# A ring of weights three experts deep, and down-projections of 80 and 96 rows split into 64 rows in array halves and the rest in array quarters

## The chip, the cores and the metric

One core of a Trainium2 chip runs the whole program. The metric is the device time of one execution in microseconds (us), as the median of several runs; the trace is of one further execution, taken by the hardware profiler.

## What is computed

One layer of a decoder over 1024 prompt tokens and 64 sample tokens (1088 in all), all in float32: a dense mixer, then a mixture of experts. Cut to what matters here:

```
x = x + concat(ya, yb) @ w_out                     # the dense mixer's output
h2 = rmsnorm(x, norm2_g)
eidx, gates = hier_route(h2, ...)                  # each token picks 2 of 32 experts
h = silu(xb @ w1[e]) * (xb @ w3[e])                # xb: the rows of h2 that picked expert e
out = h @ w2[e]                                    # w1, w3: 1024 x 512, w2: 512 x 1024
x = x + sum over the token's two experts of gate * out
y = rmsnorm(x, normf_g)
```

The weights of an expert are 6 MiB, those of all 32 are 192 MiB, and each is read once.

## The kernel before

**Dense stage.** Nine tiles of 128 tokens (the last of 64) pass through a software pipeline (`pipeline`, `step`). SP (the queue of SyncE, which issues the plain transfers) stores each finished tile twice in `store_h2`: the residual row `x2` and the normed row `h2`. POOL (GpSimd) scatters each token's number into a table by expert (`place_tile`).

**Expert stage.** The experts are 32 *blocks* b. A block has a cap m, the number of rows it computes (96, 80 or 64, by how many tokens its expert got). FIRST and FIRST + 1, the last two experts by number, come first, with a fixed cap of 96. The other 30 are sorted by their counts, and pairs (`block_pair`, s = 0 or 1) take one big and one small expert: `CLASSES` gives pairs 1 to 6 caps of 96 and 64, pairs 7 to 10 caps of 80 and 64, pairs 11 to 15 caps of 80 and 80. Pairs of one class run in one loop (`pairs`, `Fori`).

Of a block, each engine does this:

- SP loads its weights in six chunks of 1 MiB: c = 0 to 3 are w1 and w3, c = 4 and 5 are w2. A chunk stands in one of 12 places of the tile `big`; a place is loaded anew once PE has counted up `used` for it (`load_weights`). So the ring is two experts deep.
- POOL fetches the rows of the block after next by an indirect transfer into `xg` (`fetch`), the block's gates into `gslot`, and, once the outputs `ys` are there, adds them to `x3_rows` in memory by an indirect transfer (`scatter_add`).
- PE (TensorE) does the up-projections (line 1251) with the weights stationary in halves of the array (64 columns) and m rows moving; then turns the next block's rows (eight transposes, line 1097); then does the down-projection (line 1272) with the hidden rows stationary and 512 columns of w2 moving. A down-projection of 64 rows uses the two halves of the array at once, one for each half of the output columns; one of 80 or 96 rows takes the whole array for 512 columns and then again for the other 512.
- ACT (ScalarE) takes silu of the first up-projection and writes the outputs times the gates from PSUM to `ys` (with DVE taking half of them when m is 64); DVE (VectorE) multiplies the two up-projections and takes the turned rows. In block 0 DVE then also runs `plan_overflow`, 22 small operations.

A float32 matmul is two instructions for weights and two for the product in the trace. PSUM is the tile `ps` with eight banks; the down-projection's output stands in banks 5 and 6, and PE waits for the outputs of the block before to be read (`y_ready`) before it writes there.

After the last block, SP reads `x3_rows` back, ACT and DVE norm it, and SP stores the result (some 35 us, nothing of it changed).

## Time and profile before

| | before |
|---|---|
| time, median of 3 runs | 987.46 us (986.7 to 987.93) |
| the profiled execution's own time | 985.68 us |
| its span, first to last instruction | 983.5 us |
| PE busy | 901.1 us, 92% of the span |
| mean granted TensorE clock | 0.969 of full speed |
| transfers | 258.45 MB, of it 19.30 MB by the queue of POOL |

The profile's times count from the first instruction. Busy time of PE is the time in which at least one product runs; the ends of products are modelled, so steps are better measured from start to start. The share of the transfers is that of the 16 engines that move data, taken over a stretch; it reads 1.02 where packets overlap a little.

### The profile page before, as it was taken

What the parts mean: (1) busy time and instruction counts of PE and PEld (TensorE: products, weight loads), DVE (VectorE), ACT (ScalarE), POOL (GpSimd) and SP (SyncE); (2) the same over time, 40 slices, a digit from 0 to 9 for tenths busy, and PEclk for the clock granted to TensorE, in tenths of its full rate; (3) what the DMA queues carried; (4) which work ended last, traced back from release to release, by engine and by line L of the source; (5) the groups of instructions that cost most, each with busy time, mean ns of one, the idle gap of its engine ahead of it and who ended that gap; (6) DMA issues with size and microseconds to landing.
All of it is one profiled execution on the core that took longest, in us unless ns stands there. A gap on an engine that the chain in (4) does not pass through costs nothing. (4 is left out here: it accounts for less than half of the span.)

```text
span 983.5 us, 24999 instructions
## 1 busy us (share of the span) xinstructions
PE 901.1 (92%) x10538; PEld 590.9 (60%) x10538; DVE 257.3 (26%) x772; ACT 109.9 (11%) x173; POOL 154.2 (16%) x235
## 2 busy tenths in 40 slices
PE   5999999999999994899999999998899899999950
PEld 2545545454554562867786778665757667686630
DVE  1444453634545266240101011010010100001006
ACT  0210210101111012000010000000000010010104
POOL 1000100000000001212231313221312213122110
PEclk9999999999999997799999999999999999999985
DMA  9770110101001026599999999999999999999938
GB/s 346 287 271 1 44 43 0 43 0 43 21 21 43 3 68 265 195 403 400 393 393 402 400 400 393 404 391 411 394 406 407 396 405 391 407 401 395 402 97 330
DMA packets 57412, 258.45 MB, mean 263 GB/s; under 512 B 10808, under 2 KB 11888, under 8 KB 40340
## 3 DMA queue, kind: packets, MB, share of 16 engines
q1 hardware_dynamic: 47932, 238.58, 60.0%
q0 software_dynamic: 9248, 19.30, 7.9%
q8 instruction: 30, 0.49, 0.2%
q14 instruction: 10, 0.08, 0.0%
q10 hardware_dynamic: 192, 0.00, 0.0%
HBM read 240.86 MB, written 24.98 MB: 270 GB/s over the span
## 5 line engine op out<-in xcount | busy, mean ns | idle before, releaser
L1251 PEld LDWEIGHTS ps<-hT,big 128*64 128x64 f32 x8192 | 294.0, 138 | 45.0 <-issue 29.1
L1251 PE MATMUL ps<-hT,big 128*64 128x80 f32 (+2 forms) x8192 | 305.0, 234 | 14.3 <-DMA big<-in_exp_w 7.2
L1272 PE MATMUL ps<-big,poolT 128*80 128x512 f32 (+2 forms) x512 | 192.4, 595 | 5.7 <-DMA big<-in_exp_w 4.9
L1148 PE MATMUL ps<-big,hT 128*128 128x512 f32 x384 | 169.8, 602 | 2.4 <-DVE hT L803 1.4
L1272 PEld LDWEIGHTS ps<-big,poolT 128*80 128x80 f32 (+2 forms) x512 | 63.3, 149 | 111.0 <-issue 99.6
L1148 PEld LDWEIGHTS ps<-big,hT 128*128 128x128 f32 x384 | 73.4, 193 | 93.4 <-issue 89.8
L1045 DVE TENSOR_TENSOR poolT<-u,ps 128x320 f32<-128x320 f32 (+2 forms) x32 | 15.5, 484 | 416.9 <-PE ps L1251 416.9
L573 POOL DMA_INDIRECT x_rows<-xn,sidx x32 | 47.2, 1477 | 347.1 <-ACT xn L744 251.5
L550 POOL DMA_INDIRECT slot_table<-ids,dest x18 | 18.8, 1046 | 305.7 <-DVE dest L860 302.6
L1205 PE MATMUL ps<-big,yT 128*128 128x512 f32 x128 | 56.4, 593 | 0.9 <-DVE yT L930 0.9
L1221 PE MATMUL ps<-big,yT 128*128 128x512 f32 x128 | 57.0, 598 | 0.0
L744 ACT ACTIVATE xn<-ps,gslot 80x1024 f32<-80x1024 f32 (+1 forms) x22 | 24.4, 1111 | 282.3 <-PE ps L1272 282.3
L1205 PEld LDWEIGHTS ps<-big,yT 128*128 128x128 f32 x128 | 23.7, 190 | 28.0 <-issue 28.0
L1221 PEld LDWEIGHTS ps<-big,yT 128*128 128x128 f32 x128 | 23.7, 190 | 27.6 <-issue 27.3
L563 POOL DMA_INDIRECT xg<-h_rows,gidx x31 | 32.7, 1055 | 25.1 <-POOL gidx L596 25.1
L1097 PE MATMUL ps<-ident,xg 128*128 128x128 f32 x248 | 36.1, 288 | 0.5 <-issue 0.5
L568 POOL DMA_INDIRECT gslot<-gate_rows,pidx x32 | 32.4, 1011 | 21.4 <-POOL sidx L616 14.1
L962 DVE TENSOR_TENSOR hT<-ps,g2t 128x768 f32<-128x768 f32 (+1 forms) x32 | 28.0, 875 | 26.2 <-PE ps L1097 17.7
L1097 PE MATMUL ps<-ident,xn 128*128 128x128 f32 (+1 forms) x144 | 21.3, 297 | 12.9 <-DVE xn L798 8.1
L1097 PEld LDWEIGHTS ps<-ident,xg 128*128 128x128 f32 x248 | 30.2, 194 | 3.4 <-issue 0.6
L735 ACT ACTIVATE u<-ps 128x320 f32<-128x320 f32 (+2 forms) x32 | 13.9, 434 | 127.7 <-PE ps L1251 127.7
L1097 PEld LDWEIGHTS ps<-ident,xn 128*128 128x128 f32 (+1 forms) x144 | 18.6, 195 | 14.2 <-issue 9.3
(179 smaller groups left out, 491.8 us busy)
## 6 DMA issues: line engine op xcount, KB each, us to landing
big<-in_exp_w SPq DMA_DIRECT2D x192, 1024.0 KB
big<-in_w_in SPq DMA_DIRECT2D x4, 1536.0 KB, 12.1
big<-in_w_out SPq DMA_DIRECT2D x2, 2048.0 KB, 15.0
x_rows<-xres SPq DMA_DIRECT2D x8, 512.0 KB
h_rows<-xn SPq DMA_DIRECT2D x8, 512.0 KB, 2.7
big<-x_rows SPq DMA_DIRECT2D x8, 512.0 KB, 6.5
out_y_prompt<-big SPq DMA_DIRECT2D x8, 512.0 KB, 3.4
xres<-in_x_prompt SPq DMA_DIRECT2D x1, 3072.0 KB, 11.5
```

What stands on the lines that cost most here:

```text
L550: pool.indirect_dma_start(slot_table, bass.IndirectOffsetOnAxis(ap=dest[0:m, j, c:c + 1], axis=0), ids[0:m, j, c, :], None, bounds_check=N ...
L563: pool.indirect_dma_start(dst, None, h2_rows, bass.IndirectOffsetOnAxis(ap=idx.bitcast(U32), axis=0), bounds_check=last_token, oob_is_err= ...
L568: pool.indirect_dma_start(dst, None, gate_rows, bass.IndirectOffsetOnAxis(ap=idx.bitcast(U32), axis=0), bounds_check=last_pair, oob_is_err ...
L573: pool.indirect_dma_start(x3_rows, bass.IndirectOffsetOnAxis(ap=idx.bitcast(U32), axis=0), src, None, bounds_check=last_row, oob_is_err=Tr ...
L744: act.activation(ys[s][0:m, :], ps[0:m, 5:7, :].rearrange("p a n -> p (a n)"), ACT.Copy, scale=gslot[s][0:m, 0:1]).then_inc(y_ready, 1)
L962: dve.tensor_tensor(xT[:, :, 0:ways * i].rearrange("p k (w i) -> p k w i", i=i), wide.rearrange("p k (i w) -> p k w i", w=WAYS)[:, :, 0:wa ...
L1097: last = pe.transpose(ps[:, bank + c // 4, (c % 4) * P:(c % 4) * P + m], xs[:, c, :], ident[0:m, 0:m])
L1148: last = pe.matmul(ps[0:m, bank, :], hT[:, k, 0:m], win[:, k, part * AW:(part + 1) * AW], start=(k == 0), stop=(k == KD - 1))
L1205: last = pe.matmul(ps[0:m, 6, :], yT[:, k, 0:m], wout[:, k, 0:512], start=(k == 0), stop=(k == KD - 1))
L1221: last = pe.matmul(ps[0:m, 7, :], yT[:, k, 0:m], wout[:, k, 512:D], start=(k == 0), stop=(k == KD - 1))
L1251: last = pe.matmul(out[c * w:(c + 1) * w, j, 0:m], up_weights(n)[:, k, j * P + c * w:j * P + (c + 1) * w], xT[:, 4 * half + k, 0:m], start ...
L1272: last = pe.matmul(ps[first:first + m, 5 + cols, :], hhT[:, 2 * half + k, 0:m], down_weights(n)[:, k, cols * 512:(cols + 1) * 512], start= ...
```

## The change

1. The ring has 18 places (`SETS = 3`). To make room, `xres`, `yT`, `vg`, `p`, `ya` and `ptail` of the dense stage now lie in places 12 to 17, and `load_over_x` loads chunks 12 to 15 (of the third expert) while the dense stage runs, each as soon as two residual tiles are stored. Chunks 16 and 17 follow right after it.
2. Three experts are taken first with a cap of 96; the other 29 are sorted and taken big and small in turn. In all 9 blocks have a cap of 96, 13 of 80 and 10 of 64 (before 8, 14 and 10).
3. A down-projection of more than 64 rows takes rows 0 to 63 in halves (banks 5 and 6), and its other 16 or 32 rows in quarters of the array (32 columns each, 256 output columns each, bank 7). ACT and DVE write the outputs of all blocks half and half, with two further small operations each where m is over 64.
4. All loops over blocks are written out: 32 blocks in a row on each engine.
5. ACT instead of SP issues the loads of `spread` and `tabs` and the store of the gates, so that SP waits only for the first gather before it goes on with chunks 6 to 9.

```diff
-FIRST = NE - 2
-CLASSES = ((1, 7, (96, 64)), (7, 11, (80, 64)), (11, 16, (80, 80)))
+SETS = 3
+FIRST = NE - SETS
+SORTED_CAPS = (96,) * 6 + (80,) * 13 + (64,) * 10
+TURNS = [at for big in range(FIRST // 2) for at in (big, FIRST - 1 - big)] + [FIRST // 2]
+CAPS = [CAP] * SETS + [SORTED_CAPS[at] for at in TURNS]
...
-        big = sb("big", [P, 2 * CH * CHW])
+        big = sb("big", [P, SETS * CH * CHW])
...
+            def load_over_x(i):
+                sp.wait_ge(x2_stored, 16 * i)
+                n = 2 * CH + i // 2 - 1
+                sp.dma_start(chunk_dst(n, n % CH), chunk_src(FIRST + n // CH, n % CH)).then_inc(chunk_in[n], 16)
+
-            with sp.Fori(0, LAST - 1) as i:
+            for i in range(LAST - 1):
                 store_h2(i)
+                if i % 2 == 1:
+                    load_over_x(i + 1)
...
-            sp.wait_ge(table_stored, 16 * 2 * LAST)
-            sp.wait_ge(table_late, 16 * 2)
-            for w in range(WAYS):
-                sp.dma_start(spread[w:P:WAYS, :, :].rearrange("p e c -> p (e c)"),
...
-            sp.wait_ge(gate_step, 4)
-            sp.dma_start(gate_rows.rearrange("(p c) o -> p (c o)", p=P),
-                         gates.rearrange("p j c -> p (j c)")).then_inc(gates_stored, 16)
-            for s in range(2):
-                sp.wait_ge(rows_in[s], 16)
+            sp.wait_ge(rows_in[0], 16)
             sp.wait_ge(out_b, NT)
             for n in range(CH, 10):
                 load_chunk(FIRST + 1, n)
+            sp.wait_ge(x2_stored, 16 * NT)
+            load_chunk(FIRST + 2, 16)
...
+            load_chunk(FIRST + 2, 17)
             sp.wait_ge(order_ready, 1)
-            with sp.Fori(1, NE // 2) as h:
-                load_weights(h)
+            for b in range(SETS, NE):
+                at = TURNS[b - SETS]
+                turn = sp.value_load(order[0:1, at:at + 1], min_val=0, max_val=NE - 1)
+                for c in range(CH):
+                    sp.wait_ge(used, CH * (b - SETS) + c + 1)
+                    load_chunk(turn, CH * (b % SETS) + c)
...
+                if m > NS:
+                    for q in range(2):
+                        act.activation(ys[s][NS:m, 256 * q:256 * q + 256], ps[QUARTER * q:QUARTER * q + m - NS, 7, 0:256],
+                                       ACT.Copy, scale=gslot[s][NS:m, 0:1])
+                act.activation(ys[s][0:NS, 0:512], ps[0:NS, 5, :], ACT.Copy,
+                               scale=gslot[s][0:NS, 0:1]).then_inc(y_ready, 1)
...
+                if b > 0:
+                    pe.wait_ge(y_ready, b)
+                    pe.wait_ge(y_half_ready, b)
+                pe.wait_ge(hhT_ready, b + 1)
+                for half in range(2):
+                    n = first_chunk + 4 + half
+                    pe.wait_ge(chunk_in[n], turn_of)
+                    for k in range(2):
+                        for cols in range(2):
+                            last = pe.matmul(ps[NS * cols:NS * cols + NS, 5 + cols, :], hhT[:, 2 * half + k, 0:NS],
+                                             down_weights(n)[:, k, cols * 512:(cols + 1) * 512],
+                                             start=(half + k == 0), stop=(half + k == 2), skip_group_check=True)
+                        for q in range(4) if m > NS else ():
+                            last = pe.matmul(ps[QUARTER * q:QUARTER * q + m - NS, 7, 0:256], hhT[:, 2 * half + k, NS:m],
+                                             down_weights(n)[:, k, q * 256:(q + 1) * 256],
+                                             start=(half + k == 0), stop=(half + k == 2), skip_group_check=True)
+                    last.then_inc(used, 1)
```

On PE, one block with a cap of 96 read as follows before (`hT` holds the turned rows, `poolT` the hidden rows, `xg` the rows of the next block; a float32 matmul counts once here):

```order
L1251 MATMUL ps<-hT,big 64x96 x128
L1097 MATMUL ps<-ident,xg 128x128 x8
L1272 MATMUL ps<-big,poolT 96x512 x8
L1251 MATMUL ps<-hT,big 64x96 x128
L1097 MATMUL ps<-ident,xg 128x128 x8
L1272 MATMUL ps<-big,poolT 96x512 x8
```

and reads as follows now, followed by a block with a cap of 64:

```order
L1237 MATMUL ps<-hT,big 64x96 x128
L1083 MATMUL ps<-ident,xg 128x128 x8
L1258 MATMUL ps<-big,poolT 64x512 x2
L1262 MATMUL ps<-big,poolT 32x256 x4
L1258 MATMUL ps<-big,poolT 64x512 x2
L1262 MATMUL ps<-big,poolT 32x256 x4
L1258 MATMUL ps<-big,poolT 64x512 x2
L1262 MATMUL ps<-big,poolT 32x256 x4
L1258 MATMUL ps<-big,poolT 64x512 x2
L1262 MATMUL ps<-big,poolT 32x256 x4
L1237 MATMUL ps<-hT,big 64x64 x128
L1083 MATMUL ps<-ident,xg 128x128 x8
```

So eight matmuls of 512 columns became eight of 512 columns in halves and sixteen of 256 columns in quarters, and halves and quarters alternate four times in a block.

On SP, from the last tile of the dense stage to the first chunks that go by the sorted order, the rows before were (`x_rows` and `h_rows` are the two stores of a tile, `in_exp_w` the weights):

```order
L450 DMA big<-in_exp_w 128x2048 x4
L450 DMA big<-in_exp_w 128x2x1024 x2
L431 DMA x_rows<-xres 64x1024
L434 DMA h_rows<-xn 64x1024
L472 DMA spread<-slot_table 32x64 x4
L475 DMA tabs<-slot_table 96x64
L478 DMA gate_rows<-gates 128x18
L457 DMA big<-in_exp_w 128x2048 x4
```

and are now, with the seventh and eighth tile ahead of them:

```order
L410 DMA h_rows<-xn 128x1024
L416 DMA big<-in_exp_w 128x2048
L428 DMA out_pool_s<-big 8x512 x8
L431 DMA out_v_s<-v 64x512
L434 DMA big<-in_exp_w 128x2048 x4
L434 DMA big<-in_exp_w 128x2x1024 x2
L407 DMA x_rows<-big 64x1024
L410 DMA h_rows<-xn 64x1024
L441 DMA big<-in_exp_w 128x2048 x4
L441 DMA big<-in_exp_w 128x2x1024 x2
L456 TENSOR_LOAD state
```

Line 416 is one of the four chunks that now load during the dense stage; the three small transfers between the last store and chunks 6 to 9 are gone from this queue, and chunks 16 and 17 (the x2 row of line 441) go out before the sorted order is read.

## Rows read from the trace of the kernel before

**Rows 1.** Stretches: from:to, length, busy of five engines (count), clock, transfers' share, GB/s

```profile
60.00:360.00 300.00, 299.83 (x1250) 161.93 (x1250) 141.62 (x491) 36.71 (x65) 15.19 (x15) 1.00 0.09 34
...
397.00:407.00 10.00, 8.95 (x85) 8.37 (x84) 2.86 (x11) 0.00 (x0) 1.23 (x2) 0.53 0.23 52
407.00:630.00 223.00, 220.55 (x3844) 168.79 (x3842) 31.93 (x58) 18.54 (x27) 55.42 (x83) 1.00 1.02 397
630.00:790.00 160.00, 145.92 (x2537) 102.59 (x2536) 16.11 (x24) 11.58 (x18) 36.27 (x54) 1.00 1.02 402
790.00:930.00 140.00, 137.76 (x2242) 98.94 (x2240) 11.57 (x16) 12.39 (x16) 30.97 (x46) 1.00 1.02 400
930.00:947.00 17.00, 16.30 (x274) 11.32 (x272) 1.19 (x3) 1.55 (x2) 2.77 (x4) 1.00 0.49 172
```

**Rows 2.** PE in order of time: start, length, what, xcount [idle before]

```profile
569.87 10.73 PE L1251 MATMUL ps<-hT,big 128*64 128x96 f32 x256
580.53 1.16 PE L1097 MATMUL ps<-ident,xg 128*128 128x128 f32 x8
581.53 7.03 PE L1272 MATMUL ps<-big,poolT 128*96 128x512 f32 x16
588.49 8.78 PE L1251 MATMUL ps<-hT,big 128*64 128x64 f32 x256
597.20 1.16 PE L1097 MATMUL ps<-ident,xg 128*128 128x128 f32 x8
598.29 3.65 PE L1272 MATMUL ps<-big,poolT 128*64 128x512 f32 x16
601.77 5.45 PE L1251 MATMUL ps<-hT,big 128*64 128x96 f32 x128
...
860.54 9.28 PE L1251 MATMUL ps<-hT,big 128*64 128x80 f32 x256
```

**Rows 3.** PE in order of time, in the stretch 630 to 790

```profile
700.31 1.94 PE L1272 MATMUL ps<-big,poolT 128*64 128x512 f32 x8 [1.07 <-DMA big<-in_exp_w]
```

**Rows 4.** PE and SP's queue in order of time, between the two stages

```profile
395.20 1.97 PE L1280 MATMUL ps<-ident,xg 128*128 128x128 f32 x8 [4.27 <-DMA xg<-h_rows,oidx]
...
401.94 4.97 PE L1251 MATMUL ps<-hT,big 128*64 128x96 f32 x64 [1.05 <-DVE hT L962]
...
404.09 0.35 SPq L478 DMA_DIRECT2D gate_rows<-gates  x1
405.31 26.45 SPq L457 DMA_DIRECT2D big<-in_exp_w  x13
```

**Rows 5.** Queues: packets, MB, time of their packets as a share of 16 engines' span

```profile
q0 software_dynamic: 9248, 19.30, 7.9%
q8 instruction: 30, 0.49, 0.2%
```

**Rows 6.** The last block's down-projection, PE in order of time

```profile
940.38 7.07 PE L1272 MATMUL ps<-big,poolT 128*80 128x512 f32 x16 [0.69 <-issue]
```

**Rows 7.** Small matmuls of the dense stage's last tile, PE in order of time

```profile
362.39 0.33 PE L1171 MATMUL ps<-band_s,p 64*64 64x64 f32 x4
362.65 0.34 PE L1171 MATMUL ps<-band_state,state 120*64 120x64 f32 x4
```

**Rows 8.** A block in a loop's first turn, PE in order of time

```profile
469.09 0.69 PE L1251 MATMUL ps<-hT,big 128*64 128x64 f32 x16 [0.80 <-issue]
```

**Rows 9.** DVE in order of time: first and last of the 22 operations of `plan_overflow`

```profile
417.12 0.16 DVE L1007 CAST state<-state 1x32 f32<-1x32 int32 x1
...
427.82 0.21 DVE L1037 TENSOR_SCALAR state<-state 1x36 int32<-1x36 int32 x1
```

**Rows 10.** POOL and ACT in order of time, around one block of 64 rows

```profile
590.73 1.49 POOL L573 DMA_INDIRECT x_rows<-xn,sidx  x1 [10.49 <-ACT xn L744]
...
603.47 0.68 ACT L741 ACTIVATE xn<-ps,gslot 64x512 f32<-64x512 f32 x1 [10.22 <-DMA gslot<-gate_rows,pidx]
605.11 1.47 POOL L573 DMA_INDIRECT x_rows<-xn,sidx  x1 [8.84 <-DVE xn L1052]
```

More of the change, by code:

```diff
@@ L64, in reached @@
         eng.wait_ge(sem, n)
-def not_first(h, s=0):
-    return not (isinstance(h, int) and h == 0) or s > 0
 def build(nc, x_prompt, x_sample, state_pool, norm1_g, w_in, a_norm_g, a_norm_b, ws_sht, bs_th,
@@ L279, in build @@
         xq_made = sem("xq_made")
-        chunk_in = [sem(f"chunk_in{c}") for c in range(2 * CH)]
+        chunk_in = [sem(f"chunk_in{c}") for c in range(SETS * CH)]
         used = sem("used")
@@ L526, in _ @@
             pool.memset(caps[:, FIRST:NE], float(NE * CAP)).then_inc(caps_set, 1)
-            for lo, hi, (big_cap, small_cap) in CLASSES:
-                pool.memset(caps[:, lo - 1:hi - 1], float(NE * big_cap)).then_inc(caps_set, 1)
-                pool.memset(caps[:, NE - 1 - hi:NE - 1 - lo], float(NE * small_cap)).then_inc(caps_set, 1)
+            for cap in sorted(set(SORTED_CAPS)):
+                lo, n = SORTED_CAPS.index(cap), SORTED_CAPS.count(cap)
+                pool.memset(caps[:, lo:lo + n], float(NE * cap)).then_inc(caps_set, 1)
             pool.wait_ge(in_small, 16 * len(small))
@@ L634, in _ @@
             pool.wait_ge(order_ready, 1)
-            pairs(pool, block_pair)
+            for b, m in enumerate(CAPS):
+                run_block(b, m)
             for s in range(2):
@@ L747, in _ @@
-            pairs(act, block_pair)
+            act.wait_ge(table_late, 16 * 2)
+            for w in range(WAYS):
+                act.dma_start(spread[w:P:WAYS, :, :].rearrange("p e c -> p (e c)"),
+                              slot_table.rearrange("(r e) c -> r (e c)", e=NE)[w * P // WAYS:(w + 1) * P // WAYS, :])\
+                    .then_inc(spread_in, 16)
+            act.dma_start(tabs.rearrange("p e c -> p (e c)")[0:CAP, :],
+                          slot_table.rearrange("(r e) c -> r (e c)", e=NE)[0:CAP, :]).then_inc(tabs_in, 16)
@@ L749, in _ @@
+            for b, m in enumerate(CAPS):
+                run_block(b, m)
             over = act.value_load(plan[0:1, 2 * MAXO:2 * MAXO + 1], min_val=0, max_val=MAXO)
@@ L994, in _ @@
             dve.tensor_scalar(order, key_int[:, 0, :], NE - 1, None, ALU.bitwise_and).then_inc(order_ready, 1)
-            own, end, one = blk[:, 0, :], blk[:, 1, :], blk[:, 2, :]
+            owned, end, one = blk[:, 0, :], blk[:, 1, :], blk[:, 2, :]
             begin, ahead = blk[:, 3, :], key_row[:, 2, :]
@@ new lines, in run_block @@
+            def run_block(b, m):
+                h, s = b // 2, b % 2
+                turn_of, first_chunk = 16 * (b // SETS) + 16, CH * (b % SETS)
+                pe.wait_ge(xgT_ready, b + 1)
+                if b > 0:
+                    pe.wait_ge(hhT_ready, b)
+                for part, out in enumerate((up1, up3)):
+                    for half in range(2):
+                        n = first_chunk + 2 * part + half
+                        pe.wait_ge(chunk_in[n], turn_of)
+                        for k in range(4):
+                            for j in range(KF):
+                                for c in range(SPLIT):
+                                    w = P // SPLIT
+                                    last = pe.matmul(out[c * w:(c + 1) * w, j, 0:m],
+                                                     up_weights(n)[:, k, j * P + c * w:j * P + (c + 1) * w],
+                                                     xT[:, 4 * half + k, 0:m], start=(half + k + j == 0),
+                                                     stop=(half + k == 4), skip_group_check=True)
+                        last.then_inc(used, 1)
+                        if b == 0 and part + half == 0:
+                            pe.wait_ge(onehot_ready, 1)
+                            pe.matmul(ps[0:1, 4, 0:NE], key_own[0:FIRST, 0:1], oh[0][0:FIRST, :], start=True,
+                                      stop=True).then_inc(keys_done, 1)
+                if b + 1 < NE:
+                    pe.wait_ge(rows_in[1 - s], 16 * h + (32 if s else 16))
+                    turn(xg[1 - s], P, xgT_done)
+                if b > 0:
+                    pe.wait_ge(y_ready, b)
[3 more added lines that the diff above has]
+                    n = first_chunk + 4 + half
+                    pe.wait_ge(chunk_in[n], turn_of)
+                    for k in range(2):
[8 more added lines that the diff above has]
+                    last.then_inc(used, 1)
@@ L1287, in _ @@
             last.then_inc(xgT_done, 1)
-            pairs(pe, block_pair)
+            for b, m in enumerate(CAPS):
+                run_block(b, m)
             pe.wait_ge(plan_ready, 1)
```

222 lines of the change are left out of this document (80 added, 142 removed).

## The prediction

> **What bounds the kernel now.** I read the table of stretches first. In the dense stage PE is busy throughout and the transfers take 0.09 of their engines; from 407 to 930 PE and the transfers are both full, at 397 to 402 GB/s with a share of 1.02 [rows 1]. So in the expert stage two things compete, and the next question is which of them waits. PE in order of time shows both cases. In the pairs of 96 and 64 rows it runs without a gap [rows 2]; in the pairs of 80 and 64 it stands 14 us of 160 [rows 1], and what it waits for are weights: a down-projection of 64 rows is cut by 1.07 us in its middle [rows 3]. So the transfers set the pace over the stage as a whole, and PE, only a little quicker, lives off the stock in the ring.
>
> I check that with two sums. *Transfers:* SP goes on with chunk 6 at 405.31 [rows 4]; with some 1.2 us of latency the stream runs from 406.5. By then 8 of 192 chunks are there. 184 chunks of 1.049 MB are 192.9 MB, and the queue of POOL carries 19.3 MB [rows 5]; 212.2 MB at 400 GB/s take 530.5 us, so the stream ends at 937. The last stretch agrees: 0.49 of 17 us is 8.3 us, an end near 938.5 [rows 1]. *PE:* by starts, an up-projection takes 10.66 us (96), 9.21 (80, its length less the 0.07 by which the row of 96 runs into the next) or 8.71 (64), a turn 1.00 (1.09 ahead of halves), a down-projection 6.96 over the whole array and 3.48 in halves [rows 2]. With 8, 14 and 10 blocks the up-projections are 301.3 us, 31 turns 31.9, the down-projections 22 x 6.96 + 10 x 3.48 = 187.9: 521 us. The stage starts at 401.9 [rows 4] with the clock still at its lower level (0.53 of full until 407 [rows 1]), which makes the first 5 us worth half: 2.4 us. That would end at 925; it really ends at 940.38 + 6.96 = 947.3 [rows 6]. So PE loses 22 us in the stage, nearly all of it to weights, and ends ten behind the stream.
>
> **The ring and the early chunks.** Chunks 12 to 15 load in the dense stage, whose transfers stand at 0.09: 4 x 2.6 us among 300, hidden. SP is held some 3 us four times after a store, in a stage where it has nothing to do between tiles. That leaves 180 chunks: 188.7 + 19.3 = 208.0 MB, 520 us. The stream also starts sooner. SP now waits for the first gather alone, which is there when PE turns its rows at 395.20; before, three small transfers up to 404.09 stood between [rows 4], and the transfers idled (share 0.23 from 397 to 407 [rows 1]). Now chunks 6 to 9, 16 and 17 go out from 395.5 and flow from about 397; 6 x 2.6 us reach to 412, past the time when the sorted order frees the rest (before, the fifth and later issues of the same 13 at 405.31). So: 397 + 520.
>
> *Code.* With the loops written out, 22 more block bodies are fetched. All code of PE before, ten bodies and the dense stage, was 30 packets taking 0.2% of 983.5 us of the engines [rows 5]; 22 bodies are at most 66 such packets, 4.3 us, by proportion of bodies to the rest I take 3.5. The stream ends at 920.5; I add 1.5 us, as the share before pointed to 938.5 against a sum of 937: 922.
>
> **The down-projections.** Each of four steps is two slots in halves of 3.48 / 8 = 0.435 us, then quarters. A quarter moves 256 columns instead of 512, so a slot takes 0.217 and a step two of them, *if the four quarters run at once as the two halves do* (64 rows take half of 96 rows' time for the same columns [rows 2]). Together 3.48 + 1.74 = 5.22 us. No row shows quarters; if they run two at a time it is 3.48 + 3.48, one at a time 3.48 + 6.96. I take four at once, since the nearest row, the halves, overlaps fully.
>
> To this comes what changing between halves and quarters costs. The nearest rows: a turn lasts 0.09 us longer ahead of halves than ahead of the whole array [rows 2], and four small products that alternate between 64 and 120 rows of the array start 0.26 us apart [rows 7], where two slots of 64 columns are 2 x 0.054 (64 / 512 of 0.435). So a change costs 0.09 to 0.15 us there; I take 0.15, eight per block, 1.2 us, and 0 and 0.2 (the whole of a row of rows 7 less a slot) as the bounds. A big down-projection is then 5.22 + 1.2 = 6.4 us, from 5.2 to 6.8, against 6.96. The Trainium skill says so too and against this change: "TensorEngine Tiling (Array Packing)", Key Properties, states that changing the tiling mode, and not just the tile, drains the engine, with no figure. By that rule the eight changes are paid and a block gains 0.5 us; without it it would gain 1.7. No run here shows halves against quarters yet, so I go by the rows.
>
> *PE's sum after:* with 9, 13 and 10 blocks the up-projections are 302.7 us, the turns 31.9 less what I count as change, 31.0, the down-projections 22 x 6.4 + 34.8 = 175.6: 509.5 us, from 401.9 with the same 2.4 us of low clock to 913.8. Then gaps in fetching code: a block of 64 in a loop's first turn shows one of 0.80 us that no transfer or engine explains [rows 8]; the blocks of 96 beside it show none. Ten blocks of 64: 8 us. And in block 1: `plan_overflow` runs 10.9 us on DVE [rows 9], before from 417.1, now only after DVE has written its half of block 0 (over at some 422.5: 401.9, 2.4, 10.7, 1.0 and 6.4; then 1.9 us): 424.4 to 435.3, while the hidden rows of block 1 are due at about 433.4 (an up-projection after 422.5, and a little): 2 us. PE's own path ends at 923.8. The down-projection now waits for DVE's half of the block before too; that is written 1.5 to 2 us into an up-projection of 8.7 and more, so it costs nothing unless the gates come late.
>
> **The sum.** The stream's last chunk is there at 922. Its own half of a down-projection follows, 3.2 us: 925.2. PE's path alone would be there at 923.8. Two chains this close make each other wait now and then; 2 us: 927.2. Behind it two small writes of ACT of at most 0.68 us each [rows 10], some 0.4 more than before. PE ended at 947.3: 19.7 us less. From the profiled execution, 985.7 - 19.7 = 966. The median of the runs shown is 1.8 above that execution; I forecast **967 us**.
>
> **Rivals.**
> - *Quarters don't run four at once (slower).* At two at a time a big down-projection is 3.48 + 3.48 + 1.2 = 8.2 us, PE's path 22 x 1.8 = 39 us longer: 963, and the time 985.7 + 16 = 1002. One at a time gives 11.6 us and about 1075. It decides from the point where PE's path reaches 947.3: (947.3 - 923.8) / 22 above 6.4, that is 7.5 us. For it: no row has quarters. Against: halves overlap without loss. 0.14.
> - *Code becomes PE's bound.* A gap of 0.8 us in every block [rows 8], 26 instead of 8 us: 942, so PE decides and the time is 980. For it: 32 blocks without a loop. Against: no such gap stands between the blocks of 96, whose code is as long.
> - *The chain on POOL.* From one addition of outputs to the next are 14.4 us around a block of 64, with ACT waiting for the gates [rows 10]. Written-out blocks read two registers each, and big ones write two more pieces: at most 1.4 + 0.6, 16.4 us. 31 x 16.4 from 425 is 933, and the time 972; at 15.4 it is 902 and hidden. With the rival before it 0.16 together, 972 to 982.
> - *The changes of mode cost nothing* (the page's rule doesn't hold): PE's path ends at 897, the stream still decides, 964. It is inside the main case. If besides code costs the stream nothing, 960.
> - *The ring does nothing*, since the stream was full already: only the down-projections count, and a stream-bound stage gives them back; 985. Against it stand 10 us of idle engines before 407 and 10 us of chunks moved into an idle stage. 0.03.
>
> **How the numbers follow.** The main case, 960 to 972, has 0.67; code or POOL 0.16; no change 0.03; slower 0.14. 959 to 985 leaves out the slower case and little else. A measurement of this kernel tells about 0.2% (2 us) from no change: faster 0.83, same 0.03, slower 0.14.
>
> **What would show it.** The share of the transfers near 1.02 already from 397 instead of 407, four chunks' issues between the stores of the dense stage, and the stream over at about 922. PE in big blocks: a step of 1.6 us, the quarters of one slot starting together. More time of PE waiting for weights than before (some 10 to 15 us in all, spread over the second half), not less work in the stream. Wrong would be: down-projections of 7.5 us and more, gaps "issue" in every up-projection, a stream with holes after 412 (SP waiting for `used` with the ring full), or blocks 0 to 2 held by late rows of tokens, as `spread` now loads beside 6 MB of weights.

## The result, and the profile after

| | before | after |
|---|---|---|
| time, median | 987.67 us (4 runs, 986.7 to 987.93) | 978.56 us (4 runs, 977.38 to 979.4) |
| ratio to before | 1 | 0.9909, 95% interval 0.9891 to 0.9926 |
| span of the profiled execution | 983.5 us | 975.8 us |
| PE's last product ends at | 947.45 | 938.67 |

The kernel is 9 us faster, forecast were 20. The first view is the table of stretches of the kernel after, the same stretches as [rows 1]:

```profile
60.00:360.00 300.00, 299.80 (x1250) 161.84 (x1250) 141.06 (x490) 36.72 (x65) 16.05 (x16) 1.00 0.13 48
397.00:407.00 10.00, 8.95 (x76) 8.33 (x76) 2.64 (x11) 1.28 (x1) 0.57 (x2) 0.50 0.96 391
407.00:630.00 223.00, 214.30 (x4039) 159.50 (x4036) 44.22 (x81) 22.63 (x43) 55.22 (x82) 1.00 1.02 391
630.00:790.00 160.00, 146.53 (x2916) 106.18 (x2914) 24.04 (x40) 15.57 (x30) 41.71 (x63) 0.99 1.02 396
790.00:930.00 140.00, 135.59 (x2576) 93.24 (x2574) 23.94 (x40) 16.38 (x32) 29.76 (x44) 1.00 1.00 386
```

Two things are as forecast: the early chunks raise the share in the dense stage from 0.09 to 0.13, and the stream is full from 397 on (0.96, before 0.23). Two are not. PE stands 8.7 us of 223 between 407 and 630, where before it stood 2.5. And the bytes per second at the same share are 1.5% lower (391 for 397 and 396 for 402 GB/s).

PE in order of time, around a big and a small down-projection (start, length, what, count, idle before); it answers to [rows 2]:

```profile
538.07 1.08 PE L1258 MATMUL ps<-big,poolT 128*64 128x512 f32 x4
539.08 0.64 PE L1262 MATMUL ps<-big,poolT 128*32 128x256 f32 x8
539.64 1.08 PE L1258 MATMUL ps<-big,poolT 128*64 128x512 f32 x4
...
544.38 5.40 PE L1237 MATMUL ps<-hT,big 128*64 128x64 f32 x177
551.00 2.55 PE L1237 MATMUL ps<-hT,big 128*64 128x64 f32 x79 [1.21 <-issue]
553.48 1.16 PE L1083 MATMUL ps<-ident,xg 128*128 128x128 f32 x8
...
558.05 10.73 PE L1237 MATMUL ps<-hT,big 128*64 128x96 f32 x256
```

The big down-projection takes 544.38 - 538.07 = 6.31 us (forecast 6.4). The quarters of a step, forecast at two slots of 0.217 us and a change of mode, start 0.56 us before the halves that follow, so four run at once. Then, in the up-projection of 64 rows, PE stops for 1.21 us between two products, with its weights there: "issue", a wait for nothing that the profile shows. What PE waits for from 400 on, without its waits for DVE, and the queue that brings PE's code (line: us in all, times, longest; packets, MB, share):

```profile
PE ps L1237 <- issue: 19.9, 21, 2.7
PE ps L1083 <- issue: 2.0, 1, 2.0
PE ps L1258 <- DMA big<-in_exp_w: 1.2, 1, 1.2
PE ps L1237 <- DMA big<-in_exp_w: 1.0, 2, 0.7
PE ps L1258 <- issue: 0.6, 1, 0.6
```

```profile
q8 instruction: 83, 1.36, 0.5%
```

Before there were 30 packets of code [rows 5]. The weights are nearly never waited for any more (2.2 us); PE waits for its own instructions, 23 times and 22.5 us in all, in blocks of 64 and 80 rows. That these stops are waits for code can be read from the trace's record of the transfers: packets of code come some 7 us apart, and each of the 23 stops ends 1.25 to 1.54 us after such a packet has ended (the one at 551.00 after a packet that ended at 549.6). The blocks of 96 show no such stop. My reading, which no run tests by itself, is that a packet of 16 KB lasts them longer (256 products in 10.66 us instead of 7.6 to 9).

### The profile page after: what moved, and what is told of

Its sections match the earlier page's. It is cut to its first block and busy times, and to the rows that moved or that the text cites. A ratio compares the mean times of both kernels' runs of the same rounds, so it can differ in the third digit from the quotient of the medians.

```text
span 975.8 us, 25671 instructions
## 1 busy us (share of the span) xinstructions
PE 881.3 (90%) x11242; PEld 569.2 (58%) x11242; DVE 290.5 (30%) x838; ACT 120.9 (12%) x217; POOL 155.1 (16%) x232
## 5 line engine op out<-in xcount | busy, mean ns | idle before, releaser
L1258 PE MATMUL ps<-big,poolT 128*64 128x512 f32 x512 | 132.7, 612 | 4.4 <-DVE poolT L1025 2.6
L1258 PEld LDWEIGHTS ps<-big,poolT 128*64 128x64 f32 x512 | 28.5, 135 | 53.9 <-issue 48.1
L1191 PE MATMUL ps<-big 128*128 128x512 f32 x128 | 56.4, 593 | 0.9 <-DVE big L911 0.9
L1207 PE MATMUL ps<-big 128*128 128x512 f32 x128 | 57.0, 598 | 0.0
L1034 DVE TENSOR_TENSOR xn<-ps,gslot 16x256 f32<-16x256 f32 (+1 forms) x44 | 18.7, 425 | 124.6 <-PE ps L1262 124.3
L1262 PE MATMUL ps<-big,poolT 128*16 128x256 f32 (+1 forms) x704 | 55.5, 387 | 0.0
L1262 PEld LDWEIGHTS ps<-big,poolT 128*16 128x16 f32 (+1 forms) x704 | 12.4, 99 | 71.4 <-issue 71.4
L722 ACT ACTIVATE xn<-ps,gslot 16x256 f32<-16x256 f32 (+1 forms) x44 | 20.4, 463 | 270.4 <-PE ps L1262 270.2
L1191 PEld LDWEIGHTS ps<-big 128*128 128x128 f32 x128 | 23.7, 190 | 28.0 <-issue 28.0
L1207 PEld LDWEIGHTS ps<-big 128*128 128x128 f32 x128 | 23.7, 190 | 27.6 <-issue 27.3
L943 DVE TENSOR_TENSOR hT<-ps,g2t 128x768 f32<-128x768 f32 (+1 forms) x32 | 28.0, 874 | 28.6 <-PE ps L1083 18.2
L724 ACT ACTIVATE xn<-ps,gslot 64x512 f32<-64x512 f32 x32 | 21.9, 683 | 114.3 <-DMA gslot<-gate_rows,pidx 114.0
```

The lines of the kernel that those rows point to most:

```text
L724: act.activation(ys[s][0:NS, 0:512], ps[0:NS, 5, :], ACT.Copy, scale=gslot[s][0:NS, 0:1]).then_inc(y_ready, 1)
L943: dve.tensor_tensor(xT[:, :, 0:ways * i].rearrange("p k (w i) -> p k w i", i=i), wide.rearrange("p k (i w) -> p k w i", w=WAYS)[:, :, 0:wa ...
L1191: last = pe.matmul(ps[0:m, 6, :], yT[:, k, 0:m], wout[:, k, 0:512], start=(k == 0), stop=(k == KD - 1))
L1207: last = pe.matmul(ps[0:m, 7, :], yT[:, k, 0:m], wout[:, k, 512:D], start=(k == 0), stop=(k == KD - 1))
L1258: last = pe.matmul(ps[NS * cols:NS * cols + NS, 5 + cols, :], hhT[:, 2 * half + k, 0:NS], down_weights(n)[:, k, cols * 512:(cols + 1) * 51 ...
L1262: last = pe.matmul(ps[QUARTER * q:QUARTER * q + m - NS, 7, 0:256], hhT[:, 2 * half + k, NS:m], down_weights(n)[:, k, q * 256:(q + 1) * 256 ...
```

## The experiments

The theories behind the names in the expectations: **A**, PE's own chain, with gaps for fetching code under a full stream, decides the end; **B**, code is slow by itself, whatever the engines that move data carry; **C**, the stream of weights decides; **D**, the tail of the stream comes from rows of tokens that lie unevenly on the engines; **E**, the tail comes from the packets of code; **F**, it comes with a PE that lags. All ratios are to the kernel before on the same chip.

| | time, us | ratio (95% interval) |
|---|---|---|
| half the bytes | 945.9 | 0.9579 (0.9555 to 0.9602) |
| ring alone | 980.67 | 0.9934 (0.9908 to 0.9959) |
| quarters alone | 985.35 | 0.9982 (0.9971 to 0.9993) |
| PE written out alone | 997.21 | 1.0100 (1.0074 to 1.0127) |
| no early chunks | 985.67 | 0.9989 (0.9975 to 1.0004) |
| other order of pieces | 974.69 | 0.9874 (0.9844 to 0.9905) |
| rows of tokens spread otherwise | 978.99 | 0.9925 (0.9907 to 0.9942) |
| loops of six blocks | 997.13 | 1.0106 (1.0086 to 1.0125) |
| loops of three | 1043.13 | 1.0570 (1.0552 to 1.0587) |
| loops of three, other order | 1025.59 | 1.0399 (1.0378 to 1.0421) |
| before, more work for PE | 994.34 | 1.0074 (1.0057 to 1.0090) |
| third set once, loops of two | 983.43 | 0.9966 (0.9954 to 0.9978) |
| the same, other order | 979.72 | 0.9930 (0.9917 to 0.9943) |
| ring of three, then loops of two | 970.16 | 0.9828 (0.9808 to 0.9848) |

**Half the bytes of the weights**

```
+                if c < 4:
+                    dst, src = chunk_dst(n, c)[:, 0:CHW // 2], chunk_src(e, c)[:, 0:CHW // 2]
+                else:
+                    dst, src = chunk_dst(n, c)[:, 0:1, :], chunk_src(e, c)[:, 0:1, :]
...
-                    load_chunk(turn, CH * (b % SETS) + c)
+                    load_half(turn, CH * (b % SETS) + c)
```

> The changed kernel, but from block 3 on each weight transfer brings half of its bytes (the other half of the buffer keeps what stood there, so the output is not the reference's); PE's instructions are the same. The changed kernel shows some 31 gaps of PE 'issue' of 0.4 to 2.9 us, together about 35 us, where its code comes in packets about 6 us apart. Theory A (PE is held by its code, and the code is slow because the weights fill the transfer engines): with half the bytes the gaps go, PE ends at 402.5 + 2.4 + 509.5 + 2 = 916 to 920 instead of 938, and the time is 956 to 960. Theory B (the code is slow by itself, whatever the engines carry): the gaps stay, PE ends near 936 to 938, the time is 975 to 979. Theory C (the weights hold PE, the gaps cost nothing): PE is free of the weights, and the time is below 965 with the gaps still there.

945.9 us, below the 956 to 960 of theory A; the "below 965" of C was for a kernel that keeps its gaps, and this one does not. An up-projection of 64 rows without a stop, the same place of the same code as above, PE in order of time, and the last row of the stage:

```profile
480.17 7.68 PE L1245 MATMUL ps<-hT,big 128*64 128x64 f32 x256
487.79 1.17 PE L1091 MATMUL ps<-ident,xg 128*128 128x128 f32 x8
...
540.68 5.40 PE L1245 MATMUL ps<-hT,big 128*64 128x64 f32 x177
546.45 2.55 PE L1245 MATMUL ps<-hT,big 128*64 128x64 f32 x79 [0.36 <-issue]
...
906.81 0.62 PE L1270 MATMUL ps<-big,poolT 128*16 128x256 f32 x8
```

What PE waited for from 400 on besides DVE, the transfers from 407 to 630, and the queue of code:

```profile
PE ps L1245 <- issue: 1.1, 3, 0.4
```

```profile
407.00:630.00 223.00, 220.87 (x4150) 163.85 (x4146) 45.47 (x83) 22.74 (x44) 56.93 (x84) 1.00 0.80 247
```

```profile
q8 instruction: 83, 1.36, 0.6%
```

After the same 177 products the gap is 0.36 instead of 1.21 us, with the same 83 packets, and of 22.5 us of such stops 1.1 are left. PE ends at 907.4, 31.2 us sooner than after: 21.4 us of it are the stops, 2.2 the waits for weights, and the rest no view lists as idle time. So the gaps come from the load on the engines, as theory A has it (B falls).

**Each part by itself.** The ring with the old down-projection (`m` rows over the whole array when m is over 64):

```
-                            last = pe.matmul(ps[NS * cols:NS * cols + NS, 5 + cols, :], hhT[:, 2 * half + k, 0:NS],
+                            last = pe.matmul(ps[first:first + m, 5 + cols, :], hhT[:, 2 * half + k, 0:m],
...
-                        for q in range(4) if m > NS else ():
```

> The changed kernel with the old down-projection (the whole array for blocks of 96 and 80 rows, halves for 64): the ring of three and the loops written out alone. A down-projection of a big block goes from 6.31 to 6.96 us, 22 x 0.65 = 14 us more for PE, and some 10% less code. Theory A (PE with its code is the chain that ends last): 10 to 14 us more minus 2 for block 1, whose hidden rows no longer wait for the plan: 986 to 991, as slow as before the change or slower. Theory C (the stream of weights, whose last bytes land at 934.5, decides): PE has nothing to lose until 934.5, time 978 to 981.

980.67, in C's range but not for C's reason. The end of its stream, PE's last down-projection, and what PE waited for in the up-projections:

```profile
932.00:936.00 4.00, 3.13 (x72) 2.62 (x69) 0.75 (x3) 0.00 (x0) 0.00 (x0) 1.00 0.05 11
```

```profile
935.27 7.07 PE L1261 MATMUL ps<-big,poolT 128*80 128x512 f32 x16 [0.86 <-DVE poolT L1031]
```

```profile
PE ps L1239 <- issue: 18.2, 19, 1.7
```

The last weights are there at 933.4, and PE ends at 942.3, 9 us behind them, so the weights don't decide here. But neither does PE's path grow by the 10 to 14 us of A: it ends 3.7 us later than after, 1.8 of them from a later start, as its stops for code are 18.2 us instead of 22.5 and its waits for the hidden rows 0.9 instead of 2.6. As I read it, work that PE does between two packets of code is in part time for which it would have stopped. The quarters are worth 2 us on top of the ring, though they take 14 us of work from PE, and the intervals of the two ratios overlap. Next the quarters in the kernel before (the same lines the other way round):

> The kernel before with the down-projections of the changed one, and nothing else: ring of two, loops, order and start of the stream as before. A big down-projection needs 6.31 instead of 6.96 us, 22 x 0.65 = 14 us less work of PE. Theory C for the kernel before (the weights set its pace, its stream ends at 940): PE waits 14 us longer in all, the end comes 0.6 to 2 us sooner, 985 to 988. A rival, that PE and the weights hold each other up in turn, so that each us of PE counts: down to 975. The longer way of the outputs (two more pieces on ACT and on DVE) on the path: slower than before by 1 to 4.

985.35, 1.8 us less, as C has it: PE's waits for weights go from 12.1 to 28.2 us. And PE's loops written out in the kernel before:

```
-            pairs(pe, block_pair)
+            for h in range(NE // 2):
+                caps_of = (CAP, CAP) if h == 0 else next(c for lo, hi, c in CLASSES if lo <= h < hi)
+                block_pair(h, caps_of, final=(h == NE // 2 - 1))
```

> The kernel before with PE's loops over the blocks written out and nothing else: ring of two, old down-projections, same order. PE's own work without waits would end at 925 there, and it ends at 947.3 for want of weights. Theory A (code fetched under a full stream costs PE some 30 to 35 us): 925 + 33 = 958, so 10 us and more above before, 993 to 1000, with gaps of PE 'issue' as in the changed kernel. Theory C (code costs PE only what it would otherwise wait for weights): within 2 us of before, 985 to 990. My forecast's own term, 0.8 us in ten blocks: 8 us inside the 22 us of waits, so no change either.

997.21, 9.7 us more, as A has it: PE's stops "issue" go from 4.4 to 26.0 us. Written-out code costs PE more than it would otherwise wait for weights. My forecast's own term said no change.

**The early chunks left for later**

```
-                if i % 2 == 1:
-                    load_over_x(i + 1)
...
+            for n in range(2 * CH, 17):
+                load_chunk(FIRST + 2, n)
```

> The changed kernel without the early chunks: chunks 12 to 15 are loaded with 16 and 17, once the dense stage is over, instead of between its stores. 4.2 MB more in the stage in which the transfers are full, 10.5 us at 397 GB/s. Theory C: the whole of it comes back, 988 to 990, as slow as before the change. Theory A (PE's own chain ends at 938.3, the weights at 934.5 + 10.5 = 945): the weights take over, 945 + 3.2, so 985 to 989. If the stage had room (the early chunks hidden anyway): 978 to 980.

985.67: the four early chunks are worth 7 us, and without them nothing sure is left of the gain.

**Halves, quarters, quarters, halves**

```
+                    for pieces in (2, 4) if half == 0 else (4, 2):
+                        for k in range(2):
+                            for q in range(pieces if pieces == 2 or m > NS else 0):
```

> The changed kernel with the pieces of a big down-projection in another order: halves, quarters, quarters, halves instead of halves and quarters four times over. Same matmuls, same code; two changes of mode inside it instead of eight. At 0.14 us a change (6.31 less 5.2 over eight) a big block saves 0.85 us, 22 blocks 18 us of PE. Theory A, if the gaps stay as they are: PE ends 18 us sooner by itself, at 920, and the stream, whose last bytes land at 934.5, takes over: time 975 to 977. If code comes no faster than it does (16 KB in 6 us, 2.65 packets a big block = 15.9 us, less than the 17 to 18 us that a block takes), the same. Theory C: the stream decides already, 977 to 979. So a gain of more than 4 us would say that the tail of the stream is set by PE and not the other way round.

974.69, 4 us less than after and just below A's range (the intervals of the two ratios overlap a little). Its rows of PE, and what PE waits for from 400 on:

```profile
565.29 5.67 PE L1263 MATMUL ps<-big,poolT 128*64 128x512 f32 x48
570.79 6.69 PE L1237 MATMUL ps<-hT,big 128*64 128x64 f32 x222
```

```profile
PE ps L1237 <- issue: 21.8, 19, 2.7
PE ps L1263 <- DMA big<-in_exp_w: 7.8, 8, 2.3
PE ps L1237 <- DMA big<-in_exp_w: 4.7, 6, 1.3
```

A big down-projection takes 570.79 - 565.29 = 5.50 us, 0.81 less for six changes of mode: 0.135 us each. Of 18 us PE gives most back in waits for weights (12.5 us, after 2.2): the stream stands right behind PE's chain. Its last packet of weights ends at 933.2 here and at 934.5 after.

**What draws out the end of the stream?** The transfers in windows of 4 us at the end of the kernel after (last two columns: share, GB/s):

```profile
916.00:920.00 4.00, 4.00 (x30) 0.88 (x29) 0.96 (x1) 0.00 (x0) 0.00 (x0) 1.00 0.91 375
920.00:924.00 4.00, 4.00 (x68) 2.05 (x68) 1.33 (x3) 1.43 (x3) 0.00 (x0) 1.00 0.66 274
924.00:928.00 4.00, 4.00 (x124) 4.00 (x119) 0.22 (x1) 0.61 (x2) 2.21 (x4) 1.00 0.63 213
928.00:932.00 4.00, 3.48 (x102) 3.32 (x96) 0.40 (x1) 0.00 (x0) 0.56 (x1) 1.00 0.55 139
```

From 918 on the mean share is below 1, and weights still come until 934.5: some engines have nothing left while others work on. First guess, the gathered rows; the edit lays slots 64 to 95 from the other end:

```
+                    first = w * P // WAYS + n * a
+                    act.dma_start(spread[n * at * WAYS + w:n * (at + 1) * WAYS:WAYS, :, :].rearrange("p e c -> p (e c)"),
```

> The changed kernel with one thing moved: which partitions of the gathered block hold the rows of slots 64 to 95. Before, they fill the partitions from the low end, where the first 64 slots lie evenly; now from the high end. In the changed kernel the transfers' share falls from 1.0 at 916 in a long slope to 0.03 at 934, as if some of the 16 engines had more to do than others. Theory D (the rows of tokens lie unevenly on the engines, by 62 rows at most, 62 x 0.16 = 10 us between the most and the least loaded): the slope becomes steeper, the share is near 1 until 922 to 925 and the last weights land at 929 to 931 instead of 934.5. If it has another cause, the slope stays. For the time: theory C (the last weights decide): 4 us less, 974 to 975. Theory A (PE with its gaps decides, its own chain ends at 938 whatever the weights do): 977 to 979.

The slope stays (365, 214, 246, 149 GB/s in the same windows) and so does the time: D falls, as far as the partition of a row decides which engine moves it, which no run shows. The other guesses are told apart by the kernel before with more work for PE but no new code (eight products of an up-projection done once more, into bank 7):

```
+                            if half == 0 and (s == 0 or part == 0):
+                                for j in range(KF):
+                                    for c in range(SPLIT):
+                                        last = pe.matmul(ps[c * w:(c + 1) * w, 7, 0:m],
...
```

> The kernel before, in its loops of two blocks, with more to do for PE and nothing else: 48 times the first eight products of an up-projection are done once more into a spare bank (0.54 to 0.67 us each, 29 us in all). PE's own chain is then 925 + 29 = 954, behind the weights, as in the kernel with the loops written out (there 957), but without new code. The time should be 990 to 996. What it tells apart is the tail of the weights: in that one the transfers' share falls from 1 at 932 through 0.5 for 8 us to an end at 948; in the kernel before it falls within 4 us. If the tail is short here as well, the packets of code draw it out (theory E); if it is as long as there, it comes with a PE that lags behind the weights (theory F).

994.34 as expected. Its queue of code and the end of its stream, and below them those of the kernel before with the code written out:

```profile
q8 instruction: 31, 0.51, 0.2%
```

```profile
932.00:936.00 4.00, 4.00 (x11) 1.39 (x10) 0.19 (x1) 0.00 (x0) 0.00 (x0) 1.00 0.91 371
936.00:940.00 4.00, 4.00 (x63) 2.46 (x63) 0.00 (x0) 1.11 (x1) 0.00 (x0) 1.00 0.25 102
```

```profile
q8 instruction: 78, 1.28, 0.5%
```

```profile
932.00:936.00 4.00, 4.00 (x46) 2.75 (x43) 1.45 (x2) 0.00 (x0) 0.00 (x0) 1.00 0.93 358
936.00:940.00 4.00, 4.00 (x10) 1.35 (x9) 0.00 (x0) 0.00 (x0) 0.00 (x0) 1.00 0.59 247
940.00:944.00 4.00, 4.00 (x87) 3.11 (x87) 0.00 (x0) 1.11 (x1) 0.89 (x1) 1.00 0.48 198
944.00:948.00 4.00, 4.00 (x122) 4.00 (x120) 0.00 (x0) 0.44 (x1) 1.88 (x4) 1.00 0.75 168
```

Both start from the kernel before, and PE ends late in both (955 and 958). With 31 packets of code the last weights end at 939.0, with 78 at 948.3. In the second, SP has issued its last chunk by 926.3, when the share still is 1.02, so a late PE that frees its places late is not what holds the tail. So F falls, and E is what is left: the written-out code costs the stream's end 9 us as well. Spread evenly, 47 packets of 1.0 us are 3 us of 16 engines; why it is three times that is not shown.

**Loops again.** With other orders of sizes the ring of three can have loops of six or of three blocks on PE:

```
+PATTERN = (96, 64) * 6 + (80, 80, 64) * 4 + (80,) * 5
+            for lo in (SETS, SETS + 12):
+                with pe.Fori(0, 2) as g:
+                    for r in range(lo, lo + 6):
+                        run_block(r, CAPS[r], g)
```

> The changed kernel with the blocks in another order of sizes (three of 96, six pairs of 96 and 64, four times 80, 80 and 64, five of 80), so that on PE alone two loops of two turns over six blocks each do 24 of them: 20 bodies of code instead of 32. Same matmuls, same weights. Theory A: if six bodies stay at hand for the second turn, 12 of 32 blocks lose their gaps: PE's loss for code goes from 31 us to some 19 to 20, its own chain ends at 927, and the weights, whose last bytes land at 934, take over: time 974 to 977, with PE waiting for weights some 8 to 10 us, and some 58 packets of the instruction queue instead of 83. If the bodies don't stay: 83 packets, the gaps as before, 977 to 980. Theory C: no change, 977 to 980, whatever the packets.

997.13: none of these. The bodies don't stay (87 packets), and the jumps back cost: 18.6 us more than after for two.

```
+PATTERN = (96, 64, 80) * 6 + (80, 64, 80) * 3 + (64, 80)
+        xg = [sb(f"xg{s}", [P, D]) for s in range(2)] + [junk]
+            for lo, turns in ((3, 6), (21, 3)):
+                with pe.Fori(0, turns) as g:
+                    for r in range(lo, lo + SETS):
+                        run_block(r, CAPS[r], g)
```

> The changed kernel with PE's blocks in loops of three blocks: the sizes come as three of 96, six times 96, 64, 80, three times 80, 64, 80, then 64 and 80, and the gathered rows go to three buffers in turn, so that every third block is the same code for PE. 11 bodies of code instead of 32; the other engines stay written out. A body of three blocks is some 8 packets of code; loops of two blocks (5 to 6 packets) cost the kernel before nothing, a loop of six cost some 9 us at each jump back. If three blocks stay at hand: some 30 to 35 packets instead of 83, PE's gaps shrink from 31 to about 10 us, its own chain ends at 917 or before, and the weights decide: with the tail as it is (last bytes at 933 to 934) 974 to 976; if the written-out code is what draws the tail out (theory E), the last bytes land near 928 and the time is 968 to 972. If three blocks don't stay: seven jumps back of 9 us each more, about 1040.

1043.13: three blocks don't stay at hand either. The queue of code, and PE behind one of the seven jumps:

```profile
q8 instruction: 99, 1.62, 0.6%
```

```profile
694.39 1.54 PE L1239 MATMUL ps<-hT,big 128*64 128x96 f32 x15 [4.35 <-issue]
699.80 11.78 PE L1239 MATMUL ps<-hT,big 128*64 128x96 f32 x241 [3.87 <-issue]
```

PE stands 4.35 us, does 15 products and stands 3.87 us again. With that the clock falls, from 1.00 before 690 to a mean of 0.65 in the next 10 us, 0.84 in the 10 us behind them, and 1.00 again from 710 on (PE's clock is the third figure from the end):

```profile
690.00:700.00 10.00, 1.77 (x22) 1.46 (x20) 1.54 (x3) 1.61 (x3) 4.05 (x6) 0.65 1.02 396
```

So 241 products take 11.78 us, where 256 took 10.73 after. 64.6 us over seven jumps are 9.2 us each, stops and slower products together.

> The loops of three blocks and, besides, the pieces of a big down-projection in the order halves, quarters, quarters, halves. PE has 18 us less to do, which counts nothing where the weights decide: the same time as the loops of three alone, or up to 2 us less. If the loops of three don't stay at hand, 15 us less than they give.

1025.59, 17.5 us less: here, with the weights far ahead, PE's 18 us count in full.

**A ring of three where it is needed, loops where it is not.** First the third set for block 2 alone:

```
-                    sp.wait_ge(used, CH * (b - SETS) + c + 1)
+                    sp.wait_ge(used, CH * (b - (3 if b < 5 else 2)) + c + 1)
+            for lo, turns in ((3, 6), (15, 4), (23, 4)):
+                with pe.Fori(0, turns) as g:
+                    for r in range(lo, lo + 2):
+                        run_block(r, CAPS[r], g)
```

> The changed kernel with the third set of buffers used once, for block 2 and its early chunks; from block 3 on the blocks take sets 0 and 1 in turn, so that PE has its loops of two blocks again (10 bodies of code, sizes in the same order as in the changed kernel). Start of the stream, early chunks and quarters stay. Some 31 packets of code instead of 83. If code cost both (PE 31 us of gaps, the weights a longer tail): PE's own chain ends near 910, the last bytes land at 925 to 928, PE waits for weights as in the kernel before and ends 5 to 7 us behind them, at 931 to 934: time 970 to 973. If the tail has another cause: last bytes at 933 to 934, PE at 938 to 940, 977 to 979. If the stream needs the deeper ring (holes while SP waits for a free buffer): 976 to 982.

983.43, 1.4 us above the range for a stream with holes: the hole decides. Stretches of this kernel:

```profile
407.00:500.00 93.00, 89.86 (x1610) 65.06 (x1608) 24.94 (x49) 9.47 (x18) 21.08 (x31) 0.98 0.86 318
...
457.00:462.00 5.00, 5.00 (x40) 1.06 (x36) 0.48 (x1) 0.00 (x0) 0.00 (x0) 1.00 0.00 0
...
936.00:940.00 4.00, 2.88 (x53) 1.78 (x49) 0.49 (x1) 0.00 (x0) 0.00 (x0) 1.00 0.52 146
940.00:944.00 4.00, 4.00 (x36) 0.98 (x36) 0.00 (x0) 0.00 (x0) 0.00 (x0) 1.00 0.03 12
```

(1.02 - 0.86) x 93 / 1.02 = 14.6 us are lost at the start. The hole lies between 452 and 467: SP waits up to 19.8 us at a time for PE, since block 5 now takes the places of block 3, which PE begins at 462.73, behind block 2. At the end the tail is short, with 32 packets of code.

> The same with the pieces of a big down-projection in the order halves, quarters, quarters, halves. 18 us less for PE, which waits for weights anyway; quarters alone gave the kernel before 1.8 us for 14. So 1 to 3 us less than the loops of two with the third set once: 968 to 971. If PE is not waiting there (the deeper ring is missed by PE, not by the weights): up to 10 us less.

979.72, 3.7 us less, a little above the gain expected (the 968 to 971 rested on a better time for the run before it). Then the ring of three up to block 14, and loops of two from there on:

```
+DEEP = 15
-                    sp.wait_ge(used, CH * (b - SETS) + c + 1)
+                    sp.wait_ge(used, CH * (b - (SETS if b < DEEP + 2 else 2)) + c + 1)
+            for r in range(DEEP):
+                run_block(r, CAPS[r])
+            for lo, turns in ((15, 4), (23, 4)):
```

> The changed kernel with the order halves, quarters, quarters, halves, the ring of three for blocks 0 to 14 with PE's code written out, and from block 15 on the ring of two with PE's loops of two blocks (20 bodies of code instead of 32). With the order alone PE first waits for weights between 630 and 700, that is at blocks 14 to 17, so the stock of the deep ring is used up there and two sets do. If code draws out the tail: no hole at the start, a short tail, last bytes near 928 to 930, PE's end 3 us behind: time 969 to 972, the best of all. If the tail of the order alone (last bytes at 933) has another cause: 974 to 976. If the step from three sets to two leaves a hole as it does after block 2 (14 us of the transfers' time in 407 to 500): 980 and more.

970.16, within the first range, and the fastest of the kernels that load every weight. The end of its stream:

```profile
916.00:920.00 4.00, 3.80 (x103) 3.48 (x99) 0.00 (x0) 0.44 (x1) 1.72 (x4) 1.00 0.94 319
920.00:924.00 4.00, 2.72 (x51) 2.12 (x53) 0.49 (x1) 0.00 (x0) 0.00 (x0) 1.00 0.47 140
924.00:928.00 4.00, 3.04 (x38) 0.90 (x34) 0.00 (x0) 0.00 (x0) 0.00 (x0) 1.00 0.04 12
```

55 packets of code, no hole, the last weights at 926.5 and PE's end 3.5 us behind, at 930.0.

## Why the prediction was right or wrong

1. *Early chunks and start of the stream: right.* The four issues stand between the stores of the dense stage, the stream is full from 397. Leaving the early chunks out costs 7 us where 10.5 us of transfers are moved.
2. *Down-projections: right.* 6.31 us against 6.4 forecast, and a change of mode 0.135 against 0.15. The rivals of quarters two at a time and of changes of mode that cost nothing are out. That they are worth only 2 us was in the argument for the kernel before, where a stage held by the weights gives them back; in the kernel after a part comes back as stops for code (the ring with the old down-projection), which was not.
3. *`plan_overflow` in block 1: right.* In the trace DVE reaches the hidden rows of block 1 at 436.29, and PE stands 1.8 us for them (forecast 2).
4. *"Gaps in fetching code ... Ten blocks of 64: 8 us": this term failed.* The stops measured 22.5 us, and with half the bytes of the weights PE's path is 31.2 us shorter (907.4 instead of 938.67). I had taken one gap in a loop's first turn [rows 8] for the price and let the blocks of 96 speak for all others. But the blocks of 96 are those that use code most slowly, and a first turn stands behind such a block. The sign of being wrong that I had named, gaps "issue" in every up-projection, came in nine of ten blocks of 64 and twelve of thirteen of 80. The rest of PE's sum was too long by 8.4 us (915.8 against 907.4): an up-projection of 64 rows takes 487.79 - 480.17 = 7.62 instead of 8.71 us where no gap lies in it, ten times 1.09, of which a start 1.6 us later takes a part back. Nor were PE's 22 us of loss before nearly all for weights, as I had read them; the waits for weights were 12.1 us, and 4.4 were stops "issue":

```profile
PE ps L1251 <- DMA big<-in_exp_w: 7.2, 9, 1.2
PE ps L1272 <- DMA big<-in_exp_w: 4.9, 6, 1.1
```

The rival "code becomes PE's bound" gave 942 for PE and 980 for the time; it came at 938.7 and 978.6. So it was nearer to this rival than to the main case, though not with its 0.8 us in every block, and with the stream's end close behind.
5. *"The stream's last chunk is there at 922": failed as well.* It is there at 934.5. The 3.5 us for the packets of code spread them evenly over 16 engines; the kernel before with a late PE ends its stream at 939.0, and with 47 packets of code more at 948.3, 9 us later. With 55 packets instead of 83, where the ring doesn't run dry, it is 926.5. The check on the kernel before was off as well: its last weights are there at 940.3, not at 938.5. How the 12.5 us divide between the code and the rest is not shown.
6. *The sum.* PE at 938.7 and the weights' end with its half of a down-projection (934.5 + 3.2 = 937.7) fall together by chance, so taking from one alone gave little: 4 us for 18 us off PE. The 10 to 15 us of waits for weights that were to show the main case came to 2.2. The written-out code under a full stream stands behind both errors, for the stream as far as said above. With less of it the kernel took 970, 3 us above the forecast of 967 (with a quicker order of pieces, which the forecast did not have; the sum as added up gives 967.8).

That code comes in 16 KB agrees with a page: the Trainium skill, "Runtime: NRT & Kernel Launch", section "Instruction fetch mechanics", gives PE a store of 128 KiB that is refilled in blocks of 16 KiB. By 83 - 32 = 51 packets for 22 bodies a block is 2.3 packets, 38 KB; by this estimate loops of two (76 KB) stay and loops of three (114 KB) don't. That is less of a loop than the page's figure for the store. The page also calls the crossing of a block mostly hidden and says that kernels prefer full unrolling where possible; here PE stopped at 23 of the 83 packets, for 22.5 us in all, under a full stream, and the measurement decides.

What stays open: why the packets of code draw out the end of the stream more than their share of the engines (whether they sit on few engines, or hold up others' packets) was not tried; and why an up-projection of 64 rows took 8.71 us in the kernel before. In the row of [rows 2] that gave this figure PE and its weight loads stood four times for "issue", 1.5 us in all, but no packet of code came between 505 and 640.

## What to carry to other kernels

Where transfers are full, count written-out code as a transfer with a latency of its own: look for gaps "issue" between products of one loop, at the engine's fastest blocks, and keep loops that fit. A deep ring pays where a stock has been gathered (here in the idle dense stage), and needs its depth only until that stock is used up. When two chains end within a microsecond, take from both before judging a change by its time.

## What the runs showed of the hardware

- The same 79 + 177 products paused for 1.21 us at 391 GB/s and for 0.36 us at 247 GB/s, with the same packets of code.
- A loop of two blocks of this PE code was fetched once (30 packets in all); a loop of three or of six was fetched anew in each turn (99 and 87 packets), at some 9 us for each jump back.
- At one such jump PE stood 4.35 and 3.87 us, and the clock was granted at a mean of 0.65 from 690 to 700, with 1.00 in the 10 us before and from 710 on.
- 23 stops of PE each ended 1.25 to 1.54 us after a packet of its code had ended.
- Quarters of the array ran four at once (two slots and a change of mode in 0.56 us); a change between halves and quarters cost 0.135 us.
- With 47 more packets of code (16 KB each, 0.3% of the engines' time) a stream of 530 us ended 9 us later.
